# A fourth buffer for the experts' up weights, with x1 kept in DRAM meanwhile

## What was changed

- ew13 has four buffers instead of three, each in two halves. The fourth lies where x_tok and h2 were.
- x_tok is stored to DRAM (xs) when it is complete, ahead of the h2 stores, and the fourth w13 is loaded behind the third w2. x1 is loaded again as x_back, into the place of the first w13 buffer, behind the last weight load; gfin is loaded at the end too.
- The table holds turn and buffer for rings of three and four. They come from a rounded division in place of a comparison and a sum, and row_y is written after the table, not before it.
- TensorE chooses among four w13 buffers, and has two products more (WARM_ROWS) ahead of its wait for the table.
- GpSimd copies the indices of a store (item_rows) ahead of the wait for the result.
- The rows of ys are loaded from two queues, SyncE's and ScalarE's.

The core of the diff:

```diff
+RING13 = 4
+WARM_ROWS = 2
...
-        ew13 = [at(f"ew13_{b}", [P, K, 2, FF], F32, r) for b, r in enumerate((R7, R1, R0 + 16 * KB))]
+        halves = ((R7, R7 + 16 * KB), (R1, R1 + 16 * KB), (R0 + 16 * KB, R0 + 32 * KB), (R2, R4))
+        ew13 = [[at(f"ew13_{b}{h}", [P, K // 2, 2, FF], F32, halves[b][h]) for h in range(2)] for b in range(RING13)]
...
+            sp.wait_ge(S["x1_ready"], K)
+            for t in range(TT):
+                sp.dma_start(xs[t * P:(t + 1) * P, :], x_tok[:, t, :]).then_inc(S["x_stored"], 16)
             for t in range(TT):
                 sp.wait_ge(S["h2_ready"], t + 1)
                 sp.dma_start(hs[t * P:(t + 1) * P, :], h2[:, t, :]).then_inc(S["rows_stored"], 16)
             load2(2, 2)
+            sp.wait_ge(S["x_stored"], 16 * TT)
+            load13(3, 3, 0)
+            sp.wait_ge(S["rows_stored"], 16 * TT)
+            load13(3, 3, 1)
...
+            sp.wait_ge(S["m13_done"], ended(E - 4))
+            sp.wait_ge(w13_ld[0], 32 * E // RING13)
+            sp.dma_start(x_back[:, :, :], xs.rearrange("(t p) d -> p t d", p=P)).then_inc(S["x_back_ld"], 16)
             sp.wait_ge(S["all_stored"], 1)
             for t in range(TT):
-                for k in range(2):
-                    sp.dma_start(got[k][t][:, :], ys[k * T + t * P:k * T + (t + 1) * P, :]).then_inc(gathered[t], 16)
+                sp.dma_start(got[0][t][:, :], ys[t * P:(t + 1) * P, :]).then_inc(gathered[t], 16)
...
+            for _ in range(WARM_ROWS):
+                nc.tensor.matmul(mm[0][1][:, :], ident, cst[:, 0:T], start=True, stop=True)
             pe.wait_ge(S["tab_ready"], 1)
...
+            def by_buffer(buf, turn, landed, products, s, w=0):
+                if w == len(landed) - 1:
+                    pe.wait_ge(landed[w], turn)
+                    products(s, w)
+                    return
+                with pe.If(buf == w):
+                    pe.wait_ge(landed[w], turn)
+                    products(s, w)
                 with pe.Else():
+                    by_buffer(buf, turn, landed, products, s, w + 1)
...
+            act.wait_ge(S["all_stored"], 1)
+            for t in range(TT):
+                act.dma_start(got[1][t][:, :], ys[T + t * P:T + (t + 1) * P, :]).then_inc(gathered[t], 16)
...
+            def store_rows(i, s, stored):
+                if stored is not None:
+                    pool.wait_ge(y_st[s], stored)
+                nc.gpsimd.tensor_copy(item_rows[s][:, :], row_y[:, s, ds(i, 1)]).then_inc(S["y_rows"], 1)
...
             def store(i, s):
                 n = 2 * i + s
+                pool.wait_ge(S["y_rows"], n + 1)
                 pool.wait_ge(S["y_copied"], n + 1)
-                nc.gpsimd.tensor_copy(item_rows[s][:, :], row_y[:, s, ds(i, 1)]).then_inc(S["y_rows"], 1)
-                pool.wait_ge(S["y_rows"], n + 1)
...
+            with pool.Fori(1, pairs) as i:
+                store_rows(i, 0, 16 * i)
+                store_rows(i, 1, 16 * i)
                 fetch_pair(i + 2)
                 store(i, 0)
                 store(i, 1)
...
-            dve.wait_ge(S["rows_ps"], 2)
-            step(STT(row_y[:, :, :].rearrange("p s i -> p (s i)"), mm[1][1][:, 0:2 * RUNS], 2.0,
-                     half_of[:, :, :].rearrange("p s i -> p (s i)"), ALU.mult, ALU.add))
             step(V.tensor_reduce(itemf[:, :], owner, AX.X, ALU.add))
             step(TS(itemf[:, :], itemf[:, :], float(E - 1), None, ALU.min))
-            thirds = scr[:, 0:ITEMS * TURNS].rearrange("p (i j) -> p i j", j=TURNS)
...
+            for r, ring in enumerate((RING, RING13)):
+                step(TS(turnf[:, r, :], itemf[:, :], 1.0 / ring, (0.5 - ring / 2) / ring, ALU.mult, ALU.add))
...
             dve.sem_inc(S["tab_ready"], 1)
+            dve.wait_ge(S["rows_ps"], 2)
+            step(STT(row_y[:, :, :].rearrange("p s i -> p (s i)"), mm[1][1][:, 0:2 * RUNS], 2.0,
+                     half_of[:, :, :].rearrange("p s i -> p (s i)"), ALU.mult, ALU.add))
+            dve.sem_inc(S["rows_ready"], 1)
```

More of the change, by code:

```diff
@@ L44 @@
 TURNS = (E + RING - 1) // RING
+RING13 = 4
+ROUND = 1.5 * 2 ** 23
 assert TURNS <= 12
@@ L144, in build @@
         scr = at("scr", [P, ITEMS * E], F32, R6)
-        RT = R6 + 6 * KB
-        o = [RT]
+        o = [R6 + 6 * KB]
+        kept_from = R7 - 1472
         def small_tile(name, shape, dt=F32):
@@ L153, in small_tile, with kept_tile @@
             o[0] += (n + 31) // 32 * 32
-            assert o[0] <= R7
+            assert o[0] <= kept_from
+            return t
+        ko = [kept_from]
+        def kept_tile(name, shape, dt=F32):
+            n = 4
+            for s in shape[1:]:
+                n *= s
+            t = at(name, shape, dt, ko[0])
+            ko[0] += (n + 31) // 32 * 32
+            assert ko[0] <= R7
             return t
@@ L165, in build @@
         eidx = [small_tile(f"eidx{k}", [P, TT]) for k in range(2)]
-        wgt = [small_tile(f"wgt{k}", [P, TT]) for k in range(2)]
+        wgt = [kept_tile(f"wgt{k}", [P, TT]) for k in range(2)]
         ehots = small_tile("ehots", [P, 2, TT, E])
@@ L180, in build @@
         past = small_tile("past", [P, RUNS])
[L181 to L184, removed]
+        row_y = kept_tile("row_y", [P, 2, RUNS], U32)
+        row_x = kept_tile("row_x", [P, RUNS], U32)
+        item_rows = [kept_tile(f"item_rows{s}", [P, 1], U32) for s in range(2)]
+        next_rows = kept_tile("next_rows", [P, 1], U32)
         to_128 = small_tile("to_128", [P, P])
@@ L188, in build @@
         itemf = small_tile("itemf", [P, ITEMS])
-        turnf = small_tile("turnf", [P, ITEMS])
-        buff = small_tile("buff", [P, ITEMS])
+        turnf = small_tile("turnf", [P, 2, ITEMS])
         tabf = small_tile("tabf", [P, 2])
-        tab = small_tile("tab", [P, E + 2 + 2 * ITEMS], I32)
+        tab = kept_tile("tab", [P, E + 2 + 4 * ITEMS], I32)
         is_q = at("is_q", [P, 2 * TT, P], F32, R9)
         is_item = at("is_item", [P, 2 * TT, RUNS], F32, R9 + 4 * KB)
[L196 to L201, removed]
+        T_END, T_N, T_TURN, T_BUF = 0, E, E + 2, E + 2 + 2 * ITEMS
+        xgT = at("xgT", [P, K, 2 * SLOTS], F32, R6)
+        ey = [at(f"ey{s}", [P, FF], F32, R6 + 4 * KB + 2 * KB * s) for s in range(2)]
+        esig = [at(f"esig{s}", [P, FF // 2], F32, R6 + 8 * KB + 1 * KB * s) for s in range(2)]
+        eup = [at(f"eup{s}", [P, FF // 2], F32, R6 + 10 * KB + 1 * KB * s) for s in range(2)]
+        assert R6 + 12 * KB <= kept_from
         eact = [at(f"eact{s}", [P, FF // 2], F32, R9 + 1 * KB * s) for s in range(2)]
         eactT = [at(f"eactT{s}", [P, 2, P], F32, R9 + 2 * KB + 1 * KB * s) for s in range(2)]
-        gfin_sb = at("gfin_sb", [P, D], F32, R4)
+        x_back = at("x_back", [P, TT, D], F32, R7)
+        gfin_sb = at("gfin_sb", [P, D], F32, R7 + 16 * KB)
         got = [[at(f"got{k}{t}", [P, D], F32, R0 + 4 * KB * (k * TT + t)) for t in range(TT)] for k in range(2)]
@@ L208, in build @@
         hs = nc.dram_tensor("hs", [T, D], F32, kind="Internal").ap()
+        xs = nc.dram_tensor("xs", [T, D], F32, kind="Internal").ap()
         ys = nc.dram_tensor("ys", [2 * T, D], F32, kind="Internal").ap()
@@ L236, in build @@
             rows_ready x_rows y_rows x_fetch y_store w_hi_half hp_hi_ready hp_lo_ready gate_scaled
-            value_scaled xg_clear""".split()
+            value_scaled xg_clear
+            x_stored x_back_ld""".split()
         S = {n: sem(n) for n in names}
@@ L241, in build @@
         w_half_ld = [sem(f"w_half_ld{s}") for s in range(2)]
-        w13_ld = [sem(f"w13_ld{b}") for b in range(RING)]
+        w13_ld = [sem(f"w13_ld{b}") for b in range(RING13)]
         w2_ld = [sem(f"w2_ld{b}") for b in range(RING)]
@@ L279, in load13 @@
                     k = slice(h * K // 2, (h + 1) * K // 2)
-                    sp.dma_start(ew13[b][:, k, :, :], w13[e, :, k]).then_inc(w13_ld[b], 16)
+                    sp.dma_start(ew13[b][h][:, :, :, :], w13[e, :, k]).then_inc(w13_ld[b], 16)
             def load2(e, b):
@@ L297, in _, with ended, next13 @@
             load2(2, 2)
[L299 to L305, removed]
+            sp.wait_ge(S["x_stored"], 16 * TT)
+            load13(3, 3, 0)
+            sp.wait_ge(S["rows_stored"], 16 * TT)
+            load13(3, 3, 1)
+            def ended(e):
+                return sp.value_load(tab[0:1, ds(T_END + e, 1)], min_val=1, max_val=ITEMS + 1)
+            def next13(e, turn, b):
+                done = ended(e - RING13)
+                sp.wait_ge(w13_ld[b], 32 * turn)
                 sp.wait_ge(S["m13_half"], done)
@@ L309, in next13, with next2 @@
                 load13(e, b, 1)
[L311 to L317, removed]
+            def next2(e, turn, b):
+                done = ended(e - RING)
+                sp.wait_ge(w2_ld[b], 16 * turn)
                 sp.wait_ge(S["y_ps"], done)
@@ L321, in _ @@
             sp.wait_ge(S["tab_ready"], 1)
[L322 to L333, removed]
+            assert E == 2 * 12 + 8
```

(76 more changed lines are left out.)

## The computation

```python
def hier_moe(h, ...):                      # h: 512 x 1024
    g_idx = argmax(h @ w_group + b_group)  # one of 4 groups
    # top 2 of the group's 8 experts, weights softmax(top_logit) * g_p
    # each (token, expert) pair goes to a block of its expert
    def expert_block(args):
        xe, e = args
        return (silu(xe @ w1[e]) * (xe @ w3[e])) @ w2[e]   # 1024 -> 512 -> 1024
    # each token adds its two experts' outputs, weighted

x1 = x + mixer_block(x, ...)
x2 = x1 + hier_moe(rms_norm(x1, norm_ffn), ...)
out = rms_norm(x2, norm_final)
```

## Where the time went without the edit

| what | value |
| --- | --- |
| time, median of three runs | 1199.71 us |
| the profiled execution, its own time | 1196.72 us |
| its span in the profile | 1194.8 us |
| TensorE (PE) busy | 1090.6 us (91%) |
| VectorE (DVE) busy | 453.7 us (38%) |
| ScalarE (ACT) busy | 286.8 us (24%) |
| GpSimd (POOL) busy | 409.0 us (34%) |
| expert weight loads | 96 of 2048 KB, median 29.3 us from issue to landing |
| chain of work that ended last | PE 72%, DMA 16%, DVE 4%, POOL 3%, issue 3% |

### Its profile

One profiled execution on the slowest core, in us unless ns is written; L12 is line 12 of the kernel. 1 busy time (PEld: TensorE's weight loads), 2 busy tenths in 40 slices (PEclk: granted clock), 3 DMA queues, 4 the chain that ended last, 5 costly groups with the idle time before them and its releaser, 6 DMA issues.

```text
span 1194.8 us, 14559 instructions
## 1 busy us (share of the span) xinstructions
PE 1090.6 (91%) x4908; PEld 679.9 (57%) x4909; DVE 453.7 (38%) x703; ACT 286.8 (24%) x362; POOL 409.0 (34%) x382
## 2 busy tenths in 40 slices
PE   6999999999999999999999479979999977997880
PEld 4788888888788888888876323323333322332220
DVE  5999999454365235522211620100111100100005
ACT  5422232223354234423221301101111100110012
POOL 4544666455684355454451001111111101111110
PEclk8999999999999999999999679999999998999995
DMA  6122222222223132223256749999999999999955
GB/s 227 71 106 107 75 100 106 106 81 95 106 105 106 71 141 105 105 80 105 105 211 290 294 200 425 425 427 425 429 427 426 425 429 426 428 427 427 428 213 215
DMA packets 32331, 283.75 MB, mean 237 GB/s; under 512 B 6606, under 2 KB 6750, under 8 KB 12976
## 3 DMA queue, kind: packets, MB, share of 16 engines
q1 hardware_dynamic: 25856, 271.03, 55.8%
q0 software_dynamic: 6448, 12.36, 2.8%
HBM read 281.26 MB, written 13.63 MB: 247 GB/s over the span
## 4 chain that ended last, share of the span: by engine, by line
PE 72%; DMA 16%; DVE 4%; POOL 3%; issue 3%; ACT 0%; SPq 0%; POOLq 0%; DVEq 0%; ACTq 0%
PE mm L555 16%; DMA ew<-in_w 15%; PE mm L354 15%; PE mm L355 15%; PE mm L353 15%; PE mm L566 6%; POOL w_lo L860 2%; PE tr L540 1%; POOL sqv_sum L902 1%; PE st L547 1%; DMA xt<-in_xT 1%; PE st L471 1%; DVE x_tok L1398 1%; DMA got<-ys 1%; DVE hp_lo L1010 1%
## 5 line engine op out<-in xcount | busy, mean ns | idle before, releaser
L860 POOL TENSOR_TENSOR w_lo<-w_raw,w_hi 128x512 fp32r<-128x512 f32 x216 | 281.7, 1337 | 244.3 <-ACT w_hi L632 244.3
L555 PE MATMUL mm<-ew,xgT 128*64 128x512 f32 x1152 | 275.6, 623 | 42.5 <-DMA ew<-in_w 38.4
L353 PE MATMUL mm<-h_hi,w_hi 128*128 128x512 f32 x576 | 225.5, 391 | 0.0
L354 PE MATMUL mm<-h_lo,w_hi 128*128 128x512 f32 x576 | 224.3, 389 | 0.0
L355 PE MATMUL mm<-h_hi,w_lo 128*128 128x512 f32 x576 | 224.3, 389 | 0.0
L555 PEld LDWEIGHTS mm<-ew,xgT 128*64 128x64 f32 x1152 | 81.3, 142 | 208.8 <-issue 159.0
L1387 DVE TENSOR_TENSOR eup<-mm,esig 128x256 f32<-128x256 f32 x36 | 15.3, 424 | 410.5 <-ACT esig L812 410.5
L1080 DVE SCALAR_TENSOR_TENSOR tr<-zb_pad,par,tr 128x512 f32<-128x512 f32 x232 | 154.7, 739 | 0.0
L566 PE MATMUL mm<-ew,eactT 128*64 128x512 f32 x576 | 130.7, 595 | 1.0 <-ACT eactT L817 1.0
L632 ACT ACTIVATE w_hi<-w_raw 128x2048 fp32r<-128x2048 f32 x54 | 103.2, 1912 | 116.4 <-PE mm L355 109.1
L353 PEld LDWEIGHTS mm<-h_hi,w_hi 128*128 128x128 f32 x576 | 108.1, 188 | 23.4 <-issue 0.7
(11 more groups left out here) (260 smaller groups left out, 1200.2 us busy)
## 6 DMA issues: line engine op xcount, KB each, us to landing
ew<-in_w SPq DMA_DIRECT2D x96, 2048.0 KB, 29.3
w_raw<-in_stream SPq DMA_DIRECT2D x54, 1024.0 KB, 4.7
got<-ys SPq DMA_DIRECT2D x8, 512.0 KB, 7.2
w_raw<-in_stream SPq DMA_DIRECT2D x4, 512.0 KB, 8.9
xt<-in_xT SPq DMA_DIRECT2D x4, 512.0 KB, 8.4
x1T<-in_xT POOLq DMA_DIRECT2D x1, 2048.0 KB, 10.4
hs<-h SPq DMA_DIRECT2D x4, 512.0 KB, 5.2
out_dram<-x_tok SPq DMA_DIRECT2D x4, 512.0 KB, 2.6
```

The source lines that it names most:

```text
L353: nc.tensor.matmul(acc[:, :], w_hi[s][:, j, k, :], hi[:, k, :], start=(k == 0), stop=False)
L354: nc.tensor.matmul(acc[:, :], w_hi[s][:, j, k, :], lo[:, k, :], start=False, stop=False)
L555: last = nc.tensor.matmul(mm[s][0][j * SLOTS:(j + 1) * SLOTS, :], xgT[:, k, s * SLOTS:(s + 1) * SLOTS], ew13[w][:, k, j, :], start=(k == 0 ...
L860: last = TTo(w_lo[s][:, :, at_k, :], w_raw[s][:, :, at_k, :], w_hi[s][:, :, at_k, :].bitcast(F32), ALU.subtract)
```

## Forecast, written ahead of the run

The prediction took weight transfers to bound the expert loop; its terms, 9.8 + 1.5 + 0.5 + 0.7 = 12.5 us saved, gave 1187.2 us, range 1182.0 to 1193.5 us.

## Measured

Change in run time: -0.16%.

With the change the kernel takes 1196.96 us (median of 21 runs, 1195.39 to 1199.24) against 1198.91 us for the kernel before (21 runs, 1196.72 to 1201.3): ratio 0.9984, 95% interval 0.9977 to 0.9991. That is about 2 us faster where 12.5 us were forecast. The two profiled executions are single ones, 1196.97 us now and 1196.72 us before, the latter the fastest of its 21; so their spans, 1195.2 and 1194.8 us, don't show the gain, and the traces are compared stretch by stretch.

A forecast was written before the change was run, and what follows sets the result against it.

The forecast's parts named there:

- The transfers set the pace in the loop: Expert loop, 740 to 1100 us: weight transfers bound it at 427 GB/s, DMA share 1.01, TensorE busy 331.61 of 360 us.
- One w13 falls into the idle stretch ahead of the loop, so 9.8 us come off the end: Ahead of the expert loop: one w13, 4.19 MB, moves into the idle-queue hole, taking 9.8 us off the end.
- the 14.7 us that were counted: Ahead of the loop: one w13 (9.8 us) and the x1 store (4.9 us) together, about what the hole holds.
- The first product comes 1.5 us earlier: Loop start: table reduction some 2.5 us earlier, first product about 2 us earlier, counted as 1.5 us for possible queue sharing.
- The index copy leaves the path, 0.5 us: At the kernel's end: the index copy (0.19 us) and its hand-over leave the path, saving about 0.5 us.
- Two queues for the final loads give 0.7 us: At the kernel's end: two queues for the final loads save some 0.7 us.
- Reading x1 back costs nothing: Behind the last weights: reading x1 back should land while TensorE finishes the last items, at no cost.
- The deeper choice among four buffers: Expert loop: TensorE's issue stalls another 1.81 us at each of 36 items, ending near 1224 us; slower had chance 0.06.

## Looking back

### Why the prediction was wrong

The main cause: the fourth buffer did move 9.8 us of transfers into the stretch ahead of the expert loop in which the DMA queues had stood idle, but the change opened two new gaps behind it that cost 8.1 us of transfers between 703 and 725 us (262 GB/s against 420). So the last wait for a w13 ended only 1.8 us earlier. The first gap, some 2.6 us, comes from the first fetch of rows, which now ran beside the fourth w13 and took 10.4 us instead of 3.2, so that the first product and the first reload came late; the second, some 5.6 us, is SyncE's queue, which held the next w13 back behind a w2 whose buffer wasn't free. Behind the last wait the kernel then lost 2.5 us more (29.4 us to the first of the final sums, against 27.0).

With both gaps undone, and the fourth buffer kept, the kernel took 1184.8 us, 0.989 of the time before (0.9865 to 0.9913), and the last wait ended 12.8 us earlier than before the change: the 9.8 us, and 3.0 us by which the first product came earlier (693.32 against 696.29 us). With the fetch alone moved ahead of the fourth w13 it took 1190.7 us; with the order of the loads alone mended, in the loop and not at its end, 1191.1 us. Against 1196.96 us these are 6.3 and 5.9 us, and both together 12.1 us. That the times add so closely is in part chance: the last wait ended 8.1, 4.8 and 10.9 us earlier than in the changed kernel, and the sixteen products behind it took 6.59, 5.35 and 3.65 us.

Point by point:

- *The transfers set the pace in the loop.* Right: 427 GB/s from 740 to 1100 us before and after, and whatever brought the start of that stretch forward brought the last landing forward.
- *One w13 falls into the idle stretch ahead of the loop, so 9.8 us come off the end.* This is the step that failed: 1.8 us came off. The transfer did move (257 GB/s from 678 to 703 us, against 27 before; at 427 GB/s that stretch had room for some 23 us of transfers, more than the 14.7 us that were counted), but the sum took the saturated stretch to begin as it did before. It looked at how many bytes the idle stretch holds, and not at what would release the next load once four buffers were full. The release is in the diff: SyncE issues in order, w2 keeps three buffers, and a w13 with four stands behind a w2 that waits for the end of a down product. The queues moved 82 GB/s from 715 to 720 us, where they had moved 422 before; with w13 issued two experts ahead of w2 they moved 423.
- *The first product comes 1.5 us earlier: 2 us from an earlier table, less something for a first fetch that shares the queues.* The table was ready about 3 us earlier, as argued, but the sharing, put at 0.5 us, was mis-sized: the fetch took 7.2 us longer to land, and the first product came 2.75 us later instead. When the fourth w13 was issued only after the fetch had landed, the fetch took 3.4 us and the first product started at 691.7 us instead of 699.0. The Trainium skill, "DMA: Bandwidth & Descriptors", section "Queues, rings and completion order", says that each DMA engine takes turns between the queues for which it has work, packet by packet. That fits a small fetch on GpSimd's queue that slows down beside weights on SyncE's, but no run here shows that the turns make up the 7.2 us.
- *The index copy leaves the path, 0.5 us.* Right, and about that size: from the end of the last copy of a result to the start of its store went 0.8 us (1165.69 to 1166.53), against 1.2 us before (1166.07 to 1167.28).
- *Two queues for the final loads give 0.7 us,* a term put in without a row behind it. Wrong. The first sum over the loaded rows began 6.5 us after the first of these loads was issued, against 5.0 us before. In a kernel with both gaps undone it was 5.77 us with two queues and 5.74 us with one. The Trainium skill, "DMA: Bandwidth & Descriptors", section "Issuing engines are not separate DMA queues", says that transfers from several issuing engines run on the same 16 DMA engines, so that only issue time is saved. The two traces agree. What made the first pair later than before the change (the late load of gfin, the weights of the last norm, is the candidate) was not tried.
- *Reading x1 back costs nothing.* Right as far as the chain shows: no trace has the wait for it on the chain that ended last, and in the changed kernel it was issued at 1132 us and landed 29 us later, ahead of the first load of ys at 1169 us.
- *The deeper choice among four buffers* (the way to be slower) did not show: TensorE was busy 331.9 of 360 us in the loop, 331.6 before, and "issue" ahead of the first product was 1.69 us, 1.81 before.

One cost was not in the sum at all. At the last wait for weights TensorE had stood 3.8 us (2.3 us before), its granted clock was 0.66 from 1145 to 1150 us (1.00 before), and the sixteen products behind the wait took 5.10 us instead of 3.65.

### What to carry to other kernels

Where several rings of buffers are filled from one in-order queue, a deeper ring brings what its neighbours in the queue allow: write down, for each load, which product releases it, and put the loads into the order of their releases. What was free because the queues stood empty is no longer free once they are filled; look for the small transfer on the critical path that ran in that hole, and let it go first. And at the end of a saturated stretch the order of the last loads decides how much work is left behind the last landing: with w13 two experts ahead of w2 up to the last load the kernel took 1195.8 us, and 1191.1 us with the last loads in the old order.

### What the runs showed of the hardware that was not expected

The same fetch of rows took 3.2 us from issue to landing on idle queues, 3.4 us with the fourth w13 held back, and 10.3 to 10.4 us beside the weights. TensorE's granted clock fell from 1.00 to 0.50, from 2.4 to 1.2 GHz, at waits of 3.8 to 4.1 us in the last part of the kernel: sixteen products behind such a wait took 5.1 to 6.6 us, against 3.65 us behind the shorter wait before the change (2.29 us). The length of the wait alone does not settle it. In the kernel before, a wait of 2.05 us was followed by sixteen products in 5.35 us (clock 0.67 from 1071.2 to 1073.2 us), and with both gaps undone one of 3.78 us by 3.65 us (clock 1.00 from 995.4 to 999 us). In the kernel with w13 issued two experts ahead of w2 up to the last load, 2.6 us of the end are this (6.23 us against 3.6).
